# Norm of the state-space output inside the merge's chunks, first merge weights split ahead of later branches, additions on GpSimd

## The diff under test

The norm leaves the state-space stage, which now ends with y times silu(z). In the merge, y (tiles 6 and 7 of x, where it already lay) is squared by ScalarE behind the first four weight splits; TensorE sums the squares behind chunk 1; VectorE and ScalarE make the root about chunks 2 and 3; VectorE takes the reciprocal and scales y in two halves behind chunks 8 and 11; its two tiles are split behind chunk 16, ahead of the fourth branch (chunk 24). The weights of chunks 0 to 3 are split ahead of branch tiles 2 to 5. The 24 additions of chunks to the sum go from VectorE to GpSimd. The load of x waits until y has been split.

```diff
 def ssm(...):
             v.wait_ge(y_added, 2 * NS)
-            v.tensor_tensor(y, y, sz[:], ALU.mult).then_inc(gated_ready, 1)
...
+            chain.mark(v.tensor_tensor(y, y, sz[:], ALU.mult))
 def merge(...):
+        ysq, y, yroot = x[:, 0:2], x[:, 6:8], x[:, 4]
+        ysum = ps[:, 6:8]
+        def branch(k):
+            return h[:, k] if k < 6 else y[:, k - 6]
         sync:
                 if u == NC - 2:
+                    sp.wait_ge(br_lo_ready, KD)
                     sp.dma_start(x[:], io["x_keep"]).then_inc(x_loaded, 16)
         gpsimd:
+            for u, (n, d) in enumerate(chunks):
+                if n:
+                    pool.wait_ge(gated, u + 1)
+                    pool.tensor_tensor(mix[:, d], mix[:, d], th[:, u % THS], ALU.add).then_inc(added, 1)
         tensor, behind the products of chunk u:
+                if u == FIRST:
+                    pe.wait_ge(yms_ready, 1)
+                if u == Y_AT:
+                    pe.wait_ge(ysq_ready, 1)
+                    for a, z, bank in ((0, SAMPLE, 0), (SAMPLE, T, 1)):
+                        for c in range(2):
+                            last = pe.matmul(ysum[:, bank, 0:z - a], cst[:, C_ONE:C_ONE + P], ysq[:, c, a:z], start=(c == 0), stop=(c == 1))
+                    last.then_inc(ysum_done, 1)
         scalar:
             branch_hi(0)
             branch_hi(1)
-            split_hi(0)
-            for k in range(2, KD):
+            for c in range(SPLIT):
+                split_hi(c)
+            act.activation(ysq, y, ACT.Square).then_inc(ysq_ready, 1)
+            for k in range(2, 6):
                 branch_hi(k)
-            for c in range(1, SPLIT):
-                split_hi(c)
             for u, (n, d) in enumerate(chunks):
+                if u == Y_AT + 2:
+                    act.wait_ge(yms_ready, 1)
+                    act.activation(yroot, yroot, ACT.Sqrt).then_inc(yroot_ready, 1)
+                if u == 2 * KD:
+                    act.wait_ge(y_scaled, 2)
+                    branch_hi(6)
+                    branch_hi(7)
         vector (the order of the first splits as on scalar):
+            def scale_y(half):
+                a = slice(half * HALF, (half + 1) * HALF)
+                chain.link(v, v.reciprocal(yroot[:, a], yroot[:, a]))
+                for c in range(2):
+                    last = v.scalar_tensor_tensor(out=y[:, c, a], in0=y[:, c, a], scalar=vec[:, V_SG + c:V_SG + c + 1], in1=yroot[:, a],
+                                                  op0=ALU.mult, op1=ALU.mult)
+                last.then_inc(y_scaled, 1)
             for u, (n, d) in enumerate(chunks):
                 ...
-                if n:
-                    v.wait_ge(gated, u + 1)
-                    v.tensor_tensor(mix[:, d], mix[:, d], th[:, u % THS], ALU.add).then_inc(added, 1)
                 ...
                 split_lo(u + SPLIT)
+                if u == Y_AT + 1:
+                    v.wait_ge(ysum_done, 1)
+                    v.tensor_scalar(yroot, ysum.rearrange("p a b -> p (a b)")[:, 0:T], 1.0 / 256, EPS, ALU.mult, ALU.add).then_inc(yms_ready, 1)
+                if u in (KD, KD + 3):
+                    v.wait_ge(yroot_ready, 1)
+                    scale_y((u - KD) // 3)
+                if u == 2 * KD:
+                    v.wait_ge(y_scaled, 2)
+                    branch_lo(6)
+                    branch_lo(7)
```

More of the change, by code:

```diff
@@ L1192, in ssm @@
         xw = sb("x_weighted", [P, 2, 4, 64])
-        ysq, yms, yroot = th[:, 0:2, 0:T], th[:, 2, 0:T], th[:, 3, 0:T]
         (state_loaded, conv_ready, conv_tanh, z_tanh, dt_arg, dt_exp, dt_one, dt_ln, conv_silu, tok_turned, tok_copied,
          a_ready, cum_done, bc_done, bc_read, rep_ready, along_done, seg_ready, dec_ready, wd_ready, w_ready, mix_ready,
-         y_done, y_added, ysq_ready, ysum_done, yms_ready, yroot_ready, gated_ready, state_out) = (
+         y_done, y_added, state_out) = (
             sem(n) for n in ("state_loaded", "conv_ready", "conv_tanh_done", "z_tanh_done", "dt_arg", "dt_exp", "dt_one", "dt_ln",
@@ L1200, in ssm @@
                              "rep_ready", "along_done", "seg_ready", "dec_ready", "wd_ready", "w_ready", "mix_ready",
-                             "y_done", "y_added", "ysq_ready", "ysum_done", "yms_ready", "yroot_ready", "gated_ready", "state_out"))
+                             "y_done", "y_added", "state_out"))
         cts_ready = sem("c_scaled_ready")
@@ L1309, in _ @@
                 gate_turn(gate_slots(s))
[L1310 to L1313, removed]
         @block.gpsimd
@@ L1396, in _ @@
                     gates.half(pe, j)
[L1397 to L1401, removed]
         @block.vector
@@ L1545, in merge @@
     cst = g["cst"]
-    BIAS_AT = 4
+    BIAS_AT, Y_AT = 4, 1
     RAW, SPLIT, PER, THS, PAIRS = 4, 4, 2, 4, 3
@@ L1566, in merge @@
         norm2 = Spread(g, "n2", sem, g["rms2"])
-        bias = g["router_shift"]
+        bias, vec = g["router_shift"], g["vec"]
+        ysq, y, yroot = x[:, 0:2], x[:, 6:8], x[:, 4]
+        ysq_ready, ysum_done, yms_ready, yroot_ready, y_scaled = (
+            sem("merge_" + n) for n in ("ysq_ready", "ysum_done", "yms_ready", "yroot_ready", "y_scaled"))
         rw_init, rw_loaded, rws_ready, sq_ready, bias_done, bias_copied = (
@@ L1746, in branch_hi @@
             def branch_hi(k):
-                act.activation(bm_hi[:, k], h[:, k], ACT.Copy).then_inc(br_hi_ready, 1)
+                act.activation(bm_hi[:, k], branch(k), ACT.Copy).then_inc(br_hi_ready, 1)
             branch_hi(0)
             branch_hi(1)
-            split_hi(0)
-            for k in range(2, KD):
+            for c in range(SPLIT):
+                split_hi(c)
+            act.activation(ysq, y, ACT.Square).then_inc(ysq_ready, 1)
+            for k in range(2, 6):
                 branch_hi(k)
-            for c in range(1, SPLIT):
-                split_hi(c)
             for u, (n, d) in enumerate(chunks):
+                if u == Y_AT + 2:
[5 more added lines that the diff above has]
+                    branch_hi(7)
                 if n == 3 and d:
@@ L1784, in branch_lo @@
                 v.wait_ge(br_hi_ready, k + 1)
-                v.tensor_tensor(bm_lo[:, k], h[:, k], bm_hi[:, k].bitcast(F32), ALU.subtract).then_inc(br_lo_ready, 1)
+                v.tensor_tensor(bm_lo[:, k], branch(k), bm_hi[:, k].bitcast(F32), ALU.subtract).then_inc(br_lo_ready, 1)
+            def scale_y(half):
[5 more added lines that the diff above has]
+                last.then_inc(y_scaled, 1)
             branch_lo(0)
             branch_lo(1)
-            split_lo(0)
-            for k in range(2, KD):
+            for c in range(SPLIT):
+                split_lo(c)
+            for k in range(2, 6):
                 branch_lo(k)
-            for c in range(1, SPLIT):
-                split_lo(c)
             for u, (n, d) in enumerate(chunks):
@@ L1796, in _ @@
                 v.wait_ge(proj_done, u + 1)
+                if u == 2:
+                    v.wait_ge(br_lo_ready, 6)
                 dst = mix[:, d] if n == 0 else th[:, u % THS]
```

## The computation

```python
def rmsnorm(x, g): # over the last axis, eps 1e-6
    ...
def ssd_mixer(s_x, s_z, s_b, s_c, s_dt, h0, lp):
    ...
    y = y_f + rev(y_b) + lp['ssm_d'][:, None] * x4
    y = rmsnorm(y.reshape(b, L, SSM_HEADS * SSM_P) * jax.nn.silu(s_z), lp['ssm_norm'])
    return y, jnp.stack([h_f, h_b], axis=1)

def mixer_sublayer(h, lp, layer_idx, ctx):
    ...
    gates = jax.nn.sigmoid(gate_logits.astype(jnp.float32)).astype(h.dtype).reshape(b, L, N_BRANCH, D_MODEL)
    br = jnp.stack([na_out, mla_out, df_out, ssm_out], axis=2)
    proj = jnp.einsum('blnw,nwd->blnd', br, lp['w_branch'])
    out = jnp.sum(gates * proj, axis=2) @ lp['w_out']
```

## Where the time went without the edit

| | us |
|---|---|
| median of three runs | 2990.41 (2988.62 to 2992.1) |
| profiled execution, its time / its span | 2989.46 / 2987.6 |
| TensorE busy in the span | 2748.5 (92%) |
| VectorE (DVE) busy | 1982.2 (66%) |
| ScalarE (ACT) busy | 1453.5 (49%) |
| GpSimd (POOL) busy | 433.4 (15%) |
| granted TensorE clock, mean | 0.952 |

### One profiled run, no edit

How to read it: one execution, slowest core, us unless ns; L and a number is a source line. 1 busy time by engine, 2 the same in 40 slices (tenths; PEclk the granted TensorE clock), 3 DMA queues, 4 the chain that set the end, 5 groups by cost and what they waited for, 6 DMA issues and landing times. The chain is left out here.

```text
span 2987.6 us, 44986 instructions
## 1 busy us (share of the span) xinstructions
PE 2748.5 (92%) x18016; PEld 2173.5 (73%) x18016; DVE 1982.2 (66%) x2649; ACT 1453.5 (49%) x1708; POOL 433.4 (15%) x164
## 2 busy tenths in 40 slices
PE   6998999697798999999999899996978899999997
PEld 5996778596786666666689777886967766666664
DVE  3216556756737988999752374666656489988897
ACT  3214444432225777777541144443322367777773
POOL 1000000010012333433010000000100223333320
PEclk9999999898998999999999999998989799999998
DMA  8202112134948999999742111121277399999994
GB/s 314 71 29 90 54 55 66 48 92 165 384 153 296 376 390 386 386 392 383 278 158 72 54 52 56 58 63 55 85 263 259 141 333 388 383 389 386 387 390 146
DMA packets 374814, 636.67 MB, mean 213 GB/s; under 512 B 12800, under 2 KB 124416, under 8 KB 373632
## 3 DMA queue, kind: packets, MB, share of 16 engines
q1 hardware_dynamic: 368704, 614.13, 56.7%
q0 software_dynamic: 5952, 20.32, 2.8%
HBM read 588.80 MB, written 50.86 MB: 214 GB/s over the span
## 5 line engine op out<-in xcount | busy, mean ns | idle before, releaser
L2379 DVE TENSOR_TENSOR w_lo<-expert_raw,w_hi 128x2048 fp32r<-128x2048 f32 x382 | 863.8, 2287 | 72.0 <-ACT w_hi L2318 71.5
L2318 ACT ACTIVATE w_hi<-expert_raw 128x2048 fp32r<-128x2048 f32 x384 | 736.3, 1918 | 285.9 <-PE ps L2211 271.4
L2209 PE MATMUL ps<-w_hi,xe_hi 128*80 128x512 f32 x1024 | 407.9, 398 | 0.0
L2210 PE MATMUL ps<-w_lo,xe_hi 128*80 128x512 f32 x1024 | 404.0, 395 | 0.0
L2211 PE MATMUL ps<-w_hi,xe_lo 128*80 128x512 f32 x1024 | 401.0, 392 | 0.0
L2170 POOL DMA_INDIRECT h<-tok_rows,rows x32 | 271.5, 8484 | 217.9 <-DMA sum_rows<-h,rows 182.0
L1663 PE MATMUL ps<-branch_mix_hi,merge_w_hi 128*128 128x320 f32 x512 | 167.7, 328 | 52.0 <-DVE merge_w_lo L1777 44.9
L2211 PEld LDWEIGHTS ps<-w_hi,xe_lo 128*80 128x80 f32 x1024 | 152.4, 149 | 86.3 <-issue 1.6
L872 PE MATMUL ps<-h_hi,attention_gate_w_hi 128*128 128x320 f32 x640 | 207.0, 323 | 6.2 <-DVE attention_gate_w_lo L859 6.2
L2209 PEld LDWEIGHTS ps<-w_hi,xe_hi 128*80 128x80 f32 x1024 | 152.4, 149 | 80.2 <-issue 1.4
L2210 PEld LDWEIGHTS ps<-w_lo,xe_hi 128*80 128x80 f32 x1024 | 152.6, 149 | 77.4 <-issue 1.2
(11 more groups left out here) (353 smaller groups left out, 5410.0 us busy)
## 6 DMA issues: line engine op xcount, KB each, us to landing
expert_raw<-in_exp_w_gate SPq DMA_DIRECT2D x64, 2048.0 KB, 11.1
expert_raw<-in_exp_w_up SPq DMA_DIRECT2D x64, 2048.0 KB, 10.7
expert_raw<-in_exp_w_down SPq DMA_DIRECT2D x64, 2048.0 KB, 11.5
mod_raw<-in_mod_w SPq DMA_DIRECT2D x18, 2048.0 KB, 12.5
in_raw<-in_w_mix SPq DMA_DIRECT2D x20, 1024.0 KB, 5.8
attention_gate_raw<-in_w_in SPq DMA_DIRECT2D x80, 256.0 KB, 3.5
gate_tanh_back<-gate_rows SPq DMA_DIRECT2D x64, 320.0 KB, 8.2
gate_rows<-cq SPq DMA_DIRECT2D x40, 320.0 KB, 2.3
```

The lines of the kernel that those rows point to most:

```text
L2209: pe.matmul(ps[0:SLOTS, bank, :], hi[:, k, :], whi[:, s, w, :], start=(k == 0), stop=False)
L2210: pe.matmul(ps[0:SLOTS, bank, :], hi[:, k, :], wlo[:, s, w, :], start=False, stop=False)
L2318: act.activation(whi[:, (2 * i + kh) % SPLIT], raw[:, i % RAW, KH * kh:KH * kh + KH], ACT.Copy).then_inc(hi_ready, 1)
L2379: v.tensor_tensor(wlo[:, s], raw[:, i % RAW, KH * kh:KH * kh + KH], whi[:, s].bitcast(F32), ALU.subtract).then_inc(lo_ready, 1)
```

## Forecast, written ahead of the run

It took a 13.53 us serial chain and transfer-paced merge chunks as the bounds, with DVE nearly full in the last eight chunks. The terms, 2 x (-13.5 - 1.5 + 1.5) = -27 us, gave 2963 us, between 2954 and 2975.

## On the chip

Run time went down by 0.74%.

The changed kernel takes 2968.45 us (median of four runs, 2966.81 to 2969.87) against 2990.70 us before (median of four runs, 2988.62 to 2992.10): a ratio of 0.9926, with a 95% interval of 0.9912 to 0.9941. That is 22.2 us less. The profiled execution took 2969.87 us, with a span of 2968.1 us.

The account below looks back on a forecast made before the run.

Parts of the forecast that it names:

- The chain: End of the state-space stage: taking the serial norm out of it saves 13.5 us in each of two layers.
- The norm's own work: Merge chunks paced by transfers: the norm, with 4.15 us of reciprocal, fits into DVE's and TensorE's waits.
- The earlier splits of the first weights: Start of the merge: TensorE starts sooner, but transfers are already queued, so counted as nothing.
- Gate slots that come free later: Merge chunks: GpSimd's slower additions free a gate slot about 0.8 us later, costing an estimated 1.5 us per layer.
- the lighter VectorE: Last eight chunks: 24 additions fewer per layer, 0.83 us each, give back about 1.5 us per layer.
- The two last terms: Merge, per layer: 1.5 us lost to later gate slots and about 1.5 us regained in the last eight chunks.
- The prediction's way to a slower kernel: Merge: GpSimd additions at 3.0 us for 640 columns and the norm's 6.4 us exposed: +16, 3006 us; slower 0.02.

## Review

### Why the prediction held, and which of its terms was wrong

The forecast was 2963 us, 27 us less than before, in a range of 2954 to 2975 us; 2968.45 us was measured, 22.2 us less than 2990.70 us. The main cause is the one that it named: the norm was a chain of 13.53 us in which the DMA engines moved nothing (0 GB/s), ahead of a stage that is paced by its transfers. With the norm in the merge, the merge's first load is issued 1.31 us behind y times silu(z) and not 14.45 us, in the first of two layers; from there to the gating of chunk 24 it takes as long as before (79.01 us, 78.81 before), with the DMA engines as full (share 1.05, 391 and 392 GB/s). The norm's move alone, with the additions on VectorE and the first weights split in the old order, took 2963.64 us, 26.6 us less than the kernel before in the same set of runs (2990.27 us).

Point by point:

- The chain was sized at 13.5 us per layer, from the end of y times silu(z) to the end of the scaling; 13.14 and 13.17 us came out of the two layers. Right.
- The norm's own work was to fit into the waits of the chunks. It did: with the norm there and the additions on VectorE, the stretch from the merge's first load to the gating of chunk 24 took 79.21 us and 78.93 us (early and old order of the first splits), 78.81 us before. VectorE was busy 34.34 of 45 us in the middle of it, 29.82 us before.
- The earlier splits of the first weights were counted as nothing. Right: 2963.06 us with them and 2963.64 us without, both with the additions on VectorE.
- Gate slots that come free later were to cost 1.5 us per layer. No cost shows: with the additions alone moved to GpSimd, the stretch to chunk 24 took 78.70 and 79.94 us in the two layers, and it lay between 78.72 and 80.10 us in the other kernels. In that kernel VectorE waited 54.9 us for gate transfers from the second branch on, in both layers, where it waited 38.2 us before. That the full DMA queues hide the delay of one addition is the reading of these numbers; no run tested it by itself.
- The step that failed is the last one: the lighter VectorE was to give about 1.5 us per layer back in the last eight chunks (from the gating of chunk 24 to the end of the chunks). It lost 2.89 us there instead (25.30 to 28.19 us). The prediction took 0.83 us off VectorE for each addition and left its other instructions at their lengths. But the subtraction of 128x1024, which stood at 1.22 us, took 2.5 to 2.6 us whenever it met an addition on GpSimd. Over the last eight chunks of the first layer the four subtractions of 128x1024 grew from 4.9 to 10.2 us, the eight of 128x640 from 6.6 to 8.5 us and one of 128x256 from 0.4 to 1.8 us, 8.6 us in all; VectorE waited 1.5 us for the first sum, and no longer the 0.5 us for a gate that it waited before; 8 x 0.825 = 6.6 us of additions were taken off. That makes 3.0 us, where 2.89 us were measured.

The two last terms, a cost and a gain of 1.5 us, had no row that sized them, and they cancelled in the sum. Put right, they are 0 and a loss of about 2.95 us per layer, 5.9 us in all, which is nearly the 5.4 us by which the forecast missed. That the forecast is the time of the kernel with the additions left on VectorE (2963.06 us) is therefore luck in these two terms, and the range held because the chain, which was sized rightly, is most of the sum.

That the collision is enough for such a loss, without a sum that arrives later, is shown by a kernel with the additions on VectorE and useless ones on GpSimd, for which nothing waits: 2972.47 us against 2963.06 us without them. What the additions on GpSimd cost in the changed kernel is shown both ways: put back on VectorE they leave 2963.06 us, 5.4 us less than the changed kernel; moved alone they make 2995.53 us, 5.3 us more than the kernel before. The changed kernel is thus a gain of about 27 us less a loss of about 5 us.

The prediction's way to a slower kernel had the right engine and the wrong place: it priced GpSimd's addition at 3.0 us, from a row that took 9.5 us for 2048 columns, where it took 1.77 us on average, and did not price what GpSimd does to VectorE's rows. Its 6.4 us for the norm's work on VectorE are 6.65 us in the rows of the kernel before (0.82, 4.15 and 1.68 us), which changes little.

The Trainium skill, on its page SBUF — State Buffer, section "Who interferes with whom", says that a VectorE instruction with two SBUF inputs contends with a GpSimd instruction that reads SBUF, that one with at most one SBUF input (outside modes that use both ports) does not, and that the contention is an exclusive lock in which issue order decides who blocks. By that rule the traces agree: the 128x1024 subtraction, 1.22 us long by itself, ended 1.08 us behind the addition on GpSimd that it met, so it waited for nearly all of what was left of that addition. The gating, with its second input from PSUM, took 0.81 us at 749.74 us, inside additions of GpSimd from 749.57 to 754.70 us, and 816 ns on average in the kernel before.

### What to carry to other kernels

Look for short serial chains in front of a stage that its transfers pace: every microsecond that lets the first load be issued earlier came back here one for one, and the moved work cost nothing in the waits of that stage. Before work is moved from VectorE to GpSimd, look at what VectorE does in the same stretch: where that is work with two SBUF operands, count the time of both engines as one after the other, not side by side, as it came out here. And read the stage's stretches apart: the same additions were free while transfers set the pace and cost about 3 us per layer in eight chunks where VectorE did (busy 25.15 of 26 us before the change). In the chunks paced by transfers the subtractions of 128x256 grew too, but the stretch took no longer.

### What the runs showed of the hardware that was not expected

The collision goes both ways. An addition of 128x640 on GpSimd took 1.56 to 1.57 us where it started ahead of the subtraction that it met, and 2.04 to 2.09 us where a subtraction of VectorE was under way as it started. Two additions of 128x256, one of which took 0.68 us beside a gating, took 2.34 us together between VectorE's subtractions and additions. The reciprocal of 128x320, with one SBUF input, kept its 2.14 us while GpSimd added (at 744.00 us in the changed kernel, with GpSimd adding from 740.41 to 745.51 us, 1.5 us of it beside the reciprocal; the one at 736.02 us met no addition and took 2.14 us too).

For the addition itself, the Trainium skill's page GPSIMD Engine Reference, section "4.1 Engine selection", has GpSimd about twice as slow as VectorE on two inputs; 1.57 us against 0.825 us for 128x640 agrees.
